# Transposing part of the attention outputs by DMA instead of on TensorE

## What was changed

In groups two to seven (`g` from 1 to 6) the first three quads are transposed by a DMA that SyncE issues, from `OS` into one of two new tiles `OT2` in SBUF; the fourth quad, and all of the first and the last group, stay on TensorE. VectorE multiplies the three quads with the gate in slots three, five and seven, after that slot's normalization, where it was two, four and six. On SyncE's queue the third transpose stands before `swap_k`, which stood before the second load of x in the group and now stands behind it. Left out of the diff below are the names of two new semaphores.

```diff
@@ -158,6 +158,7 @@
         sinkexp = sb("sinkexp", [128, 16], F32)
         small = sb("small", [128, 48], F32)
         neghalf = sb("neghalf", [128, 4], F32)
+        OT2 = [sb("ot%d" % i, [128, 2, 2, 128], BF16) for i in range(2)]
         epsb = sb("epsb", [128, 1], F32)
 
 
@@ -222,6 +223,14 @@
         def gr(g):
             return GR[:, g % 2, :, :]
 
+        def quad_by_dma(g, qd):
+
+            return (g - 1) * 3 + qd + 1 if 0 < g < NG - 1 and qd < 3 else 0
+
+        def quads_by_pe(g, qd):
+
+            return sum(1 for a in range(g + 1) for b in range(4) if (a, b) <= (g, qd) and not quad_by_dma(a, b))
+
         def hload_count(g):
             return 16 * (g // RING + 1)
 
@@ -328,6 +337,8 @@
                 i = 4 * g + qd
                 if i == 4 * NG - 1:
                     e.wait_ge(s["v_on"], 2 * i + 2)
+                if quad_by_dma(g, qd):
+                    return
                 claim_tp("v_oT", i + 1)
                 for r in range(2):
                     for b in range(2):
@@ -732,11 +743,19 @@
                                 ).then_inc(s["v_on"], 1)
 
             def oT(g, qd):
-                e.wait_ge(s["p_oT"], 4 * g + qd + 1)
+                j = quad_by_dma(g, qd)
+                if j:
+                    e.wait_ge(s["dot%d" % (j % 2)], 16 * ((j + 1) // 2))
+                else:
+                    e.wait_ge(s["p_oT"], quads_by_pe(g, qd))
                 if qd % 2 == 0:
                     e.wait_ge(s["v_sga"], 2 * g + qd // 2 + 1)
                 o_ = gr(g)[:, 2 * qd:2 * qd + 2, :]
-                e.tensor_tensor(out=o_, in0=tpo, in1=o_, op=ALU.mult).then_inc(s["v_oT"], 1)
+                if j:
+                    e.tensor_tensor(out=o_.rearrange("p r (b t) -> p r b t", b=2), in0=OT2[j % 2][:].rearrange("p b r t -> p r b t"),
+                                    in1=o_.rearrange("p r (b t) -> p r b t", b=2), op=ALU.mult).then_inc(s["v_oT"], 1)
+                else:
+                    e.tensor_tensor(out=o_, in0=tpo, in1=o_, op=ALU.mult).then_inc(s["v_oT"], 1)
 
             def silu_a(i):
                 e.wait_ge(s["a_tga"], i + 1)
@@ -976,7 +995,9 @@
 
                     if sl == 0 and g > 0:
                         oT(g - 1, 3)
-                    elif sl in (2, 4, 6) and k != 2:
+                    elif sl in (2, 4, 6) and k != 2 and not quad_by_dma(g, sl // 2 - 1):
+                        oT(g, sl // 2 - 1)
+                    elif sl in (3, 5, 7) and quad_by_dma(g, sl // 2 - 1):
                         oT(g, sl // 2 - 1)
                     elif k == 3:
                         oT(0, 0)
@@ -1500,6 +1521,16 @@
                 e.dma_start(out=hr(g, True).rearrange("p k t -> p (k t)"), in_=hscr[g]
                             ).then_inc(s["dh%d" % ((g + NG) % RING)], 16)
 
+            def oT(g, qd):
+                i, j = 4 * g + qd, quad_by_dma(g, qd)
+                if not j:
+                    return
+                e.wait_ge(s["v_on"], 2 * i + 2)
+                if j > 2:
+                    e.wait_ge(s["v_oT"], i - (2 if qd < 2 else 1))
+                e.dma_start_transpose(out=OT2[j % 2][:].rearrange("p b r t -> p (b r) t"), in_=OS[qd % 2].rearrange("p b c -> p (b c)")
+                                      ).then_inc(s["dot%d" % (j % 2)], 16)
+
             def y_store(i):
                 e.wait_ge(s["v_ya"], i + 1)
                 e.dma_start(out=yscr[i], in_=YS[i % 2][:].rearrange("p c t -> p (c t)")).then_inc(s["dys%d" % (i % 2)], 16)
@@ -1544,6 +1575,7 @@
                 last = g == NG - 1
                 if 2 * g + 6 < NBLK:
                     x_load(2 * g + 6)
+                oT(g, 0)
                 if g + 1 < NG:
                     h_store(g + 1)
                 if g == NG - 2:
@@ -1554,11 +1586,13 @@
                     c_load(1)
                 if g > 0:
                     y_store(2 * g - 2)
+                oT(g, 1)
                 if not last:
                     swap_q(2 * g + 2)
-                    swap_k(g + 1)
                     if 2 * g + 7 < NBLK:
                         x_load(2 * g + 7)
+                    oT(g, 2)
+                    swap_k(g + 1)
                 if g == NG - 3:
                     h_reload(0)
                 if g > 0:
```

More of the change, by code:

```diff
@@ L29 @@
 SEM_NAMES = (
-    "dx0 dx1 dx2 dconst dpos0 dpos1 dnw dgup dlate dlow dkv dtab dcs0 dcs1 dsw dswk dhs0 dhs1 dhs2 dhs3 dh0 dh1 dh2 dh3 "
+    "dx0 dx1 dx2 dconst dpos0 dpos1 dnw dgup dlate dlow dkv dtab dcs0 dcs1 dsw dswk dot0 dot1 dhs0 dhs1 dhs2 dhs3 dh0 dh1 dh2 dh3 "
     "dys0 dys1 dyl0 dyl1 dxb0 dxb1 dst0 dst1 "
```

## The computation

```python
q = rope(a_q.reshape(bsz, t, A_HEADS, A_HEAD_DIM), positions)
k = rope(a_k.reshape(bsz, t, A_KV_HEADS, A_HEAD_DIM), positions)
v = a_v.reshape(bsz, t, A_KV_HEADS, A_HEAD_DIM)
o_a = sliding_window_attention(q, k, v, a_sinks[layer]) * jax.nn.silu(a_gate)
y_a = jnp.einsum('bte,ed->btd', o_a, w_a_proj[layer])
```

## The kernel as it stood

| what | value |
|---|---|
| TensorE busy | 688.5 us, 92% of the span |
| VectorE busy | 419.2 us, 56% |
| ScalarE, GpSimd busy | 273.6 us, 197.2 us |
| TensorE share of the chain that ended last | 82% |
| VectorE, issue, DMA share of that chain | 6%, 4%, 3% |
| copies `r<-r` on SyncE's queue, 128 KB each | 64, landing in 2.3 us |
| copies `ro<-ro` on SyncE's queue, 32 KB each | 32, landing in 2.2 us |
| loads `x<-x`, 512 KB each | 27, landing in 4.3 us |

### One profiled run, no edit

The page is one execution under the profiler, slowest core; times in us unless marked ns, Lnnn a source line. Parts: engine busy times, 40 slices in busy tenths (PEclk is TensorE's granted clock), DMA queues, the critical chain, the costliest instruction groups (busy, mean ns, idle before and its releaser), DMA issues.

```text
span 749.7 us, 16453 instructions; the slowest of 8 cores (745.0 to 749.7 us)
## 1 busy us (share of the span) xinstructions
PE 688.5 (92%) x6320; PEld 549.6 (73%) x6320; DVE 419.2 (56%) x682; ACT 273.6 (36%) x419; POOL 197.2 (26%) x200
## 2 busy tenths in 40 slices
PE   0728799999999999999999999999999999999993
PEld 0516588888888888876978858678587785877961
DVE  4545657676768675654544475264644645544453
ACT  2232343434343434245422453414533236322321
POOL 3024202222222221230151422405215042160420
PEclk9969899999999999999999999999999999999998
DMA  8999923338733233299983113121040220402113
GB/s 198 196 185 248 182 72 86 106 92 181 166 97 92 73 96 97 75 188 171 183 177 74 34 52 100 43 85 56 30 128 15 57 72 15 127 15 81 48 46 137
DMA packets 33195, 78.29 MB, mean 104 GB/s; under 512 B 4475, under 2 KB 7163, under 8 KB 33118
## 3 DMA queue, kind: packets, MB, share of 16 engines
q1 hardware_dynamic: 22142, 55.54, 24.3%
q0 software_dynamic: 10976, 21.69, 18.6%
HBM read 71.91 MB, written 17.56 MB: 119 GB/s over the span
## 4 chain that ended last, share of the span: by engine, by line
PE 82%; DVE 6%; issue 4%; DMA 3%; ACT 1%; POOL 1%; SPq 1%; DVEq 0%; POOLq 0%; ACTq 0%
PE bigB L260 28%; PE bigA L260 27%; PE bigA L270 7%; PE bigB L270 6%; PE ps L311 2%; DMA r<-r 2%; PE pk L323 2%; PE tp L334 1%; DMA ws<-pos 1%; PE ps L464 1%; PE pk L478 1%; PE tp L487 1%; PE ps L466 1%; PE tp L278 1%; DVE r L694 1%
## 5 line engine op out<-in xcount | busy, mean ns | idle before, releaser
L260 PE MATMUL bigB<-hR,ws 128*128 128x256 bf16 x1568 | 184.0, 277 | 0.1
L260 PE MATMUL bigA<-hR,ws 128*128 128x256 bf16 x1504 | 176.0, 276 | 4.7 <-DMA ws<-w_units 3.1
L260 PEld LDWEIGHTS bigB<-hR,ws 128*128 128x128 bf16 x1568 | 153.9, 99 | 22.5 <-issue 2.4
L260 PEld LDWEIGHTS bigA<-hR,ws 128*128 128x128 bf16 x1504 | 147.5, 99 | 26.4 <-issue 6.7
L1085 ACT ACTIVATE ra<-ps 128x1024 bf16<-128x1024 f32 x60 | 61.4, 1023 | 80.6 <-PE ps L311 80.6
L1320 POOL TENSOR_TENSOR ra<-r 128x256 bf16<-128x256 f32 x64 | 49.2, 797 | 150.0 <-DMA r<-r 150.0
L260 PE MATMUL bigA<-GR,ws 128*128 128x256 bf16 x544 | 62.2, 273 | 2.7 <-DVE r L794 1.0
L260 PEld LDWEIGHTS bigA<-GR,ws 128*128 128x128 bf16 x544 | 52.6, 98 | 10.0 <-issue 3.9
L260 PE MATMUL bigB<-GR,ws 128*128 128x256 bf16 x480 | 54.8, 272 | 0.9 <-DVE r L794 0.6
L260 PEld LDWEIGHTS bigB<-GR,ws 128*128 128x128 bf16 x480 | 46.6, 98 | 7.0 <-issue 1.4
L1351 POOL TENSOR_TENSOR wkv<-cs,ys 128x1024 bf16<-128x1024 f32 x15 | 32.7, 2178 | 68.7 <-DVE cs L857 68.7
(11 more groups left out here) (170 smaller groups left out, 1026.3 us busy)
## 6 DMA issues: line engine op xcount, KB each, us to landing
ws<-w_units POOLq DMA_DIRECT2D x18, 1024.0 KB, 17.7
x<-x SPq DMA_DIRECT2D x27, 512.0 KB, 4.3
r<-r SPq DMA_DIRECT2D x64, 128.0 KB, 2.3
out<-x SPq DMA_DIRECT2D x15, 512.0 KB, 4.4
hscr<-hR SPq DMA_DIRECT2D x8, 512.0 KB, 2.8
yscr<-ys SPq DMA_DIRECT2D x16, 256.0 KB, 2.8
hR<-hscr SPq DMA_DIRECT2D x8, 512.0 KB, 3.9
ys<-yscr SPq DMA_DIRECT2D x16, 256.0 KB, 2.7
```

The lines of the kernel that those rows point to most:

```text
L260: m = e.matmul(p[:, c * 256:(c + 1) * 256], lhsT=w[:, k, c * 128:(c + 1) * 128], rhs=src[:, k, :], start=(k == 0), stop=(k == 7))
```

## On the chip

Slower: a run takes 0.95% more time than it did.

The changed kernel takes 755.92 us, the median of four runs (755.67 to 756.22), against 748.83 us for the kernel before, measured beside it: 1.0095 of the time, with an interval of 1.0078 to 1.0113. It is 7.1 us slower. All eight cores are slower: their spans in the profiled execution are 749.7 to 754.5 us, where they were 745.0 to 749.7. Two executions further down, of 866 and 869 us, in which four cores ran at a granted clock of about 0.81 instead of 0.97 to 0.98, are left out of the times.

The account below looks back on a forecast made before the run. The prediction took TensorE to bound the kernel where the change acts: 4.1 us removed less 2.1 us for the multiply saves 2.0 us, 748.6 to 746.6 us. It predicted 746.8 us, range 743.8 to 756.

Parts of the forecast that it names:

- TensorE's saving: In groups two to seven, eighteen quads' transposes leave TensorE at 0.23 us each: 4.1 us of work off the path.
- The multiply in slot seven: On VectorE, about 0.35 us added before the mask of slot seven, paid in full in six groups: 2.1 us.
- slot five has room: On VectorE, slot five was said to have room for the moved multiply of 0.41 us.
- The transfer is hidden: Transposing DMAs, wanted seven to eleven us after issue, stay hidden up to three times a 128 KB copy's 2.3 us.
- The strongest way to the slower side: Key copies behind the third transpose on SyncE's queue: 3.0 us delay stops TensorE 1.2 us in six groups; 754 us.

## Review

### Why the prediction was wrong

The main cause: in group four the first transposing DMA was issued 3.8 us after GpSimd had started to load two weight units of 1 MB each, and it landed 13.0 us after its issue, where 2.3 us is its median. VectorE, which executes in order, waited 6.9 us for it with the next mask behind the wait; TensorE stood still for 5.2 us and then ran its next dense unit in 5.57 us instead of 3.66, at a granted clock of 0.53. That group grew from 37.1 to 44.4 us, against a loss of 7.1 us in the whole time. With that one group's transposes put back on TensorE the kernel took 748.8 us, 0.7 us less than the kernel before (749.48 beside it); with the weight loads moved two groups on, the time stayed at 755.2 to 755.8 us and the stall moved with them. With plain copies of the same bytes in place of that group's three transposes (its output is then not transposed), one execution took 750.19 us: the copies landed late too, in 7.9 to 11.1 us for the first two, but TensorE stood still for 0.3 to 1.8 us only.

- **TensorE's saving: right.** The forecast was 0.23 us for each of eighteen quads. The slots that lost their transposes went from 4.39 to 4.17 us and from 6.16 to 5.94 us.
- **The multiply in slot seven: right.** The forecast was that VectorE has no room there and that 0.35 us is paid in full in each group. The slot went from 4.32 to 4.65 us, and with the multiply put behind the mask it went back to 4.32 in the groups where the keys were in time; that kernel, with group four on TensorE, took 747.27 us. A quiet group gained the difference between saving and price, 0.34 us (37.04 to 36.70). The price is smaller than the saving, so this term did not turn the sign. That slot five has room was not quite right: in group three the slot was 0.1 to 0.3 us longer on four of the eight cores, where the multiply took 0.76 to 0.91 us instead of 0.42.
- **The transfer is hidden: the step that failed.** The prediction took the landing of a 128 KB copy, 2.3 us, a median over the whole program, and reckoned that three times that would still be hidden in the seven to eleven us from issue to use. In the five groups without the loads that holds: VectorE waited for none of their fifteen transposes. It waited for the first one of group four, which took 5.7 times the median, while TensorE needed it about eight us after its issue. (The next one of the same group took 12.6 us, hidden by the stall of the first.) The trace of the kernel before had the warning. In its group four the 512 KB store of h landed in 11.1 us, where its median is 2.8. Four of the very 128 KB copies whose median of 2.3 us the prediction took, issued in that stretch, landed in 6.1 to 6.5 us. And the DMA engines were fully busy:

```profile
hscr<-hR SPq DMA_DIRECT2D x1, 512.0 KB, 11.1
```

```profile
L1479 SPq DMA_DIRECT2D r<-r x4: 513/572/1084, 188.5 to 190.3; - x4
...
DMA to landing us min/median/max: 6.1/6.3/6.5
```

```profile
175.00:180.00 5.00, 5.00 (x56) 4.20 (x54) 3.84 (x8) 3.65 (x5) 0.62 (x1) 1.00 0.98 251
180.00:185.00 5.00, 5.00 (x55) 4.29 (x52) 2.37 (x9) 2.04 (x3) 0.56 (x1) 1.00 1.00 192
185.00:190.00 5.00, 5.00 (x56) 4.32 (x54) 4.46 (x7) 1.02 (x1) 0.00 (x0) 1.00 1.08 228
190.00:195.00 5.00, 5.00 (x65) 4.43 (x64) 3.64 (x9) 2.23 (x3) 0.00 (x0) 1.00 1.11 240
```

  All three are of the slowest core of the kernel before. The first is the row of that store among its DMA issues between 160 and 210 us (count, size, landing). The second is the view of the 128 KB copies' line between 184 and 200 us. The third has the stretches, with granted clock, DMA share (0.98 to 1.11) and GB/s at the end. TensorE is busy throughout: before the change it waited for none of those transfers, so the saturated stretch cost nothing and did not show as a wait. The change put a wait into it.
- **The strongest way to the slower side: the wrong one.** The forecast feared the key copies, which the third transpose now precedes, at 1.2 us in each of six groups and 754 us. The delay of 3.0 us behind this was assumed and not read from a row. Keys did come late, but in the attention groups TensorE waited for them three times on the slowest core, 0.7 us at the most and 1.4 us in all. That the time came out near the feared one, 9 us above the predicted 746.8, is luck: the reason is another.
- **What remains open** is why the first transpose of the group is held up longer than a plain copy of the same bytes in its place (11.7 to 14.0 us against 7.9 to 9.4 on the eight cores; for the second the ranges overlap). Most of the loss hangs on it, since with the copies there the kernel took 750.19 us in its one execution. A transpose goes in 544 packets where the copy goes in 144, but no run varied the packets alone.

The Trainium skill, page "DMA: Bandwidth & Descriptors", section "Queues, rings and completion order", says that each DMA engine takes turns between the queues that have work for it, one packet at a time. It would fit this that the transfer with 544 packets came through the weight loads later than the one with 144, 13.1 us against 8.6 in the mean of the first ones; but no run here shows the turns themselves, nor that the packets counted in the profile are those that take turns.

### What to carry to other kernels

When work moves from an engine to a DMA, price the DMA in each place where it will be issued, not by its median: look in the trace of the kernel before for the landing times and the DMA share of that very stretch, above all where bulk loads run that nobody waits for yet. If one of many places is saturated, leave that one as it was. And where a multiply joins a full slot of an in-order engine, put it behind the instruction that the critical engine waits for.

### What the runs showed of the hardware that was not expected

- In a quiet stretch a transposing DMA of 128 KB lands as fast as a plain copy of 128 KB, 2.3 us each by their medians. The Trainium skill, page "Advanced Engine Details and Errata", section "X-Bar Transpose (TRN2)", says that on this chip transposing DMAs are as fast as regular ones; that agrees with these medians, and not with the stretch of the weight loads, where the first transpose took 11.7 to 14.0 us and the copy in its place 7.9 to 9.4.
- Issuing a transposing DMA takes 1.2 us on SyncE's queue (the middle one of the three durations in ns), where a plain copy of the same bytes takes 0.5 us:

```profile
L1531 SPq DMA_TRANSPOSE ot<-ro x18: 1189/1218/1555, 101.4 to 312.5; - x18
```

- A stall of 5.2 us on TensorE was followed by 2.3 us more in the next slot, at a granted clock of 0.53. The stall of 1.6 us behind the plain copy was followed by none: the granted clock stayed at 1.00, and slot four kept its 5.93 us on all eight cores.
